# Order of squares, divisions and residuals in a two-layer hybrid decoder trunk

### What does this kernel compute?

```python
h = rms_norm(x, pre_mix_norm[i])
z = h @ w_in[i]
z_a, z_b, z_c, z_d = jnp.split(z, [3 * GW, 5 * GW, 7 * GW], axis=-1)
out_a = rms_norm(merge_heads(moba_attention(qa, ka, va)), out_norm_a[i])   # blocks of 256, top 3 and own
out_b = rms_norm(spatial_gating(z_b, ...), out_norm_b[i])                  # gMLP, chunks of 128
out_c = rms_norm(conformer_conv(z_c, ...), out_norm_c[i])                  # depthwise conv, width 31
out_d = merge_heads(rms_norm(diff_attention(...), diff_subln_g[i]) * (1.0 - lam_init))
y = jnp.concatenate([out_a, out_b, out_c, out_d], axis=-1) @ w_out[i]
x = x + rms_norm(y, post_mix_norm[i])
u = causal_dwconv(rms_norm(x, pre_ffn_norm[i]) @ w_up[i], ffn_conv_w[i], ffn_conv_b[i])   # width 3
g, val = jnp.split(u, 2, axis=-1)
f = (jax.nn.gelu(g) * val) @ w_down[i]                                     # d_ff 2816
x = x + rms_norm(f, post_ffn_norm[i])
gate = jax.nn.sigmoid(rms_norm(x, pe_gate_norm[i]) @ w_pe_gate[i])
x = x + gate * (p[i] @ w_pe_proj[i])
```

### Which lines change?

Three orders are changed, and no arithmetic. In the first pass the token xq of the next tile (eight squares on ScalarE, first layer only) moves behind K's and Q's projections of the present one. Within one attention step the tokens F1, F2 and diag are sorted to the end. In the dense half the residual pieces of tile 2 of w_out go one to a step instead of two, over eight steps, so that four of them fall into U of tile 0; those of tile 3 go from every second step, U 1 to U 15, to two of every three, U 6 to U 16, and the factor rsY of tile 3 goes from U 0 to U 5.

```diff
+        LAST_IN_STEP = ("F1", "F2", "diag")
...
             for t in range(NT):
+                first += [("p0", "a", 0, "k", t), ("proj", "a", 0, "k", t), ("p0", "a", 0, "q", t), ("proj", "a", 0, "q", t)]
                 if t + 1 < NT:
                     first += norm_x(t + 1, ("xq",))
-                first += [("p0", "a", 0, "k", t), ("proj", "a", 0, "k", t), ("p0", "a", 0, "q", t), ("proj", "a", 0, "q", t), ("rot", "a", 0, "k", t)]
+                first += [("rot", "a", 0, "k", t)]
                 first += [("v0", "a", 0, t), ("vp", "a", 0, t), ("rot", "a", 0, "q", t)]
...
-                body += slots[i]
+                body += sorted(slots[i], key=lambda tok: tok[0] in LAST_IN_STEP)
...
-                place(RESID, n0 + 4 + c // 2 if t < NT - 1 else STEP_OF["U", 0, 1 + 2 * c], ("o", t, c))
-            place(RSY, n0 + 4, ("o", t))
+                place(RESID, n0 + 4 + c // 2 if t < 2 else n0 + 4 + c if t == 2 else STEP_OF["U", 0, 6 + 3 * c // 2], ("o", t, c))
+            place(RSY, n0 + (4 if t < NT - 1 else 9), ("o", t))
```

### What does the profiler show before the change?

One profiled execution on the slowest core, in us unless ns is written; L12 is line 12 of the kernel. 1 busy time (PEld: TensorE's weight loads), 2 busy tenths in 40 slices (PEclk: granted clock), 3 DMA queues, 4 the chain that ended last, 5 costly groups with the idle time before them and its releaser, 6 DMA issues.

```text
span 2352.5 us, 40624 instructions; the slowest of 8 cores (2339.0 to 2352.5 us)
## 1 busy us (share of the span) xinstructions
PE 2128.1 (90%) x11344; PEld 992.8 (42%) x11344; DVE 1400.1 (60%) x2121; ACT 1417.7 (60%) x2234; POOL 958.9 (41%) x979
## 2 busy tenths in 40 slices
PE   4889888889899999999889898888899999999997
PEld 2534444434344444444345444444344443444443
DVE  4665626563875837566666563465458677374746
ACT  4647676886664637363454676778866465373623
POOL 3451403344762616262616333124376363161622
PEclk9999999999999999999999999999999999999999
DMA  7525353822264454443543345355214644544426
GB/s 175 135 39 91 61 80 59 124 75 81 89 175 137 141 164 148 140 147 114 150 140 59 57 72 90 59 91 95 94 41 146 172 143 150 159 144 142 137 84 192
DMA packets 68674, 270.12 MB, mean 115 GB/s; under 512 B 8336, under 2 KB 10128, under 8 KB 64816
## 3 DMA queue, kind: packets, MB, share of 16 engines
q1 hardware_dynamic: 55456, 210.30, 28.1%
q0 software_dynamic: 13008, 57.22, 16.5%
HBM read 305.83 MB, written 57.67 MB: 155 GB/s over the span
## 4 chain that ended last, share of the span: by engine, by line
PE 57%; issue 12%; POOL 10%; ACT 9%; DVE 7%; DMA 4%; SPq 0%; ACTq 0%; POOLq 0%; DVEq 0%
PE psp L1092 13%; PE psp L1102 11%; PE psp L903 6%; POOL yt L1866 6%; PE psp L922 5%; PE psp L972 4%; ACT P L1185 3%; PE psp L825 3%; PE psp L840 3%; POOL fT L1879 3%; PE psp L862 3%; PE psp L1113 2%; DVE tap L1700 2%; PE psp L1081 1%; DMA wgs<-wgt_s 1%
## 5 line engine op out<-in xcount | busy, mean ns | idle before, releaser
L1092 PE MATMUL psp<-hT_sb,wups 128*128 128x512 bf16 x2816 | 630.2, 380 | 24.3 <-DVE tap L1702 14.7
L1185 ACT ACTIVATE P<-psp 128x1024 bf16<-128x1024 f32 x480 | 415.9, 893 | 149.4 <-PE psp L903 77.1
L1092 PEld LDWEIGHTS psp<-hT_sb,wups 128*128 128x128 bf16 x2816 | 271.0, 98 | 369.0 <-issue 54.9
L1102 PE MATMUL psp<-fT,wdns 128*128 128x512 bf16 x1408 | 314.5, 379 | 10.2 <-DMA wdns<-wdn_s 6.6
L1700 DVE SCALAR_TENSOR_TENSOR tap<-psp,pv_sb,tap 128x511 f32<-128x511 f32 x352 | 262.6, 746 | 75.8 <-ACT tap L1400 63.0
L1400 ACT ACTIVATE tap<-psp,pv_sb 128x512 f32<-128x512 f32 x352 | 269.1, 775 | 37.0 <-PE psp L1092 34.4
L1702 DVE SCALAR_TENSOR_TENSOR tap<-psp,pv_sb,tap 128x510 f32<-128x510 f32 x352 | 263.3, 748 | 38.4 <-DVE tap L1700 2.3
L1326 ACT ACTIVATE sq<-psp 128x512 bf16<-128x512 f32 x128 | 76.1, 596 | 290.4 <-PE psp L1102 260.3
L1879 POOL TENSOR_TENSOR fT<-tap 128x512 bf16<-128x512 f32 x176 | 225.9, 1285 | 56.9 <-ACT tap L1405 49.0
L1692 DVE TENSOR_SCALAR yt<-psp,pv_sb 128x512 f32<-128x512 f32 x96 | 71.9, 749 | 276.6 <-ACT sq L1326 276.6
L1866 POOL TENSOR_TENSOR yt<-yt,rsY 128x512 f32<-128x512 f32 x128 | 169.9, 1333 | 117.8 <-ACT rsY L1331 117.8
(11 more groups left out here) (187 smaller groups left out, 3076.7 us busy)
## 6 DMA issues: line engine op xcount, KB each, us to landing
wups<-wup_s SPq DMA_DIRECT2D x176, 512.0 KB, 3.3
wdns<-wdn_s SPq DMA_DIRECT2D x64, 704.0 KB, 4.6
wup_s<-w_up POOLq DMA_DIRECT2D x44, 512.0 KB, 8.6
wgs<-wgt_s SPq DMA_DIRECT2D x32, 512.0 KB, 5.0
wdn_s<-w_down POOLq DMA_DIRECT2D x16, 704.0 KB, 12.8
ws<-w_in POOLq DMA_DIRECT2D x40, 256.0 KB, 7.0
xst<-xT SPq DMA_DIRECT2D x16, 512.0 KB, 11.8
x<-xT SPq DMA_DIRECT2D x4, 2048.0 KB, 9.6
```

What stands on the lines that cost most here:

```text
L1092: i = e.matmul(pair[:, gi, :], lhsT=wups[n % 3][:, kc, gi, :], rhs=hT[:, kc, sl(t)], start=kc == 0, stop=kc == 7)
L1102: i = e.matmul(bank, lhsT=wdns[n % 2][:, j, :], rhs=fT[:, j, :], start=j == 0, stop=j == NJ - 1)
L1185: e.activation(out=p_slot(st)[:, :, c0:512], in_=PS.of("s", l, *st)[:, :, c0:512], func=AF.Exp, scale=0.125 if st[0] == "a" else DSCALE).t ...
```

### How long did it take before?

| what | value |
|---|---|
| time, median of 3 runs | 2356.18 us (lowest 2353.92) |
| profiled execution, its own time | 2354.06 us |
| its span, slowest core | 2352.5 us (cores 2339.0 to 2352.5) |
| TensorE (PE) busy | 2128.1 us, 90% |
| ScalarE (ACT) busy | 1417.7 us, 60% |
| VectorE (DVE) busy | 1400.1 us, 60% |
| GpSimd (POOL) busy | 958.9 us, 41% |
| chain that ended last | PE 57%, issue 12%, POOL 10%, ACT 9%, DVE 7%, DMA 4% |

### What was expected?

The prediction took TensorE, busy for 90% of the span, as the bound. Its gains of 6 us (first pass), 4 us (attention) and 6 us (w_out to up projection) made 16 us off 2356.2, so 2340 us, range 2323 to 2355.

### Faster or slower?

Change in run time: -0.39%.

The changed kernel takes 2349.30 us (median of 18 runs) against 2357.74 us (18 runs of the kernel before beside it). The ratio is 0.9961, 95% interval 0.9951 to 0.9971: about 9 us, or 0.4%, faster. In some executions a die ran at a lower clock and the time was longer (5 of 18 before, 6 of 18 after, and cores 0 to 3 in the profiled execution of the sort alone); the medians hold all executions, the ratios and intervals leave these out. The profiled execution took 2351.92 us, near the top of the spread of the other twelve, so its rows show less than that gain: the mean span of its eight cores is 2341.7 us, against 2346.5 us before.

What follows compares the result with a forecast made beforehand.

Steps and rivals of the forecast that it cites:

- The start: First pass, first layer only: rotation and V run while the next x is still coming; about 6 us gained.
- the later tiles: First pass, tiles after the first: under 1 us gained in each, squares behind the second copy being the new limit.
- The attention steps: Attention, both layers: projection copies no longer wait behind a division, but exponentials may; net gain 2 us a layer, 4 us.
- the loss: Attention, both layers: ScalarE waits for the projection before dividing, delaying the next exponential; TensorE already waited 17.6 us for exponentials.
- From w_out to the up projection: Both layers: earlier writes of hT gain 4 us, moved residual work costs 1 us; net 3 us a layer, 6 us.
- The first sentence of the argument: Whole kernel: TensorE is busy for 90% of the span, so only its idle time can be won back.

### Why was the prediction right in its range and wrong in its parts?

**The outcome.** The change made the kernel 0.4% faster, 2349.30 us against 2357.74. The main cause of the gain is the first pass: with the squares moved alone, that pass is 7.7 us shorter in the trace, and no later stage changes length by more than 0.8 us. The main cause of its being so small is the sort in the attention steps, which run in four phases in each layer, named a0, d0, a1 and d1: in the changed kernel the first two phases of the two layers are 7.3 and 8.0 us shorter and the last two 9.5 and 8.5 us longer. With the sort kept out of the last two phases and all else as in the change, the kernel took 0.989 of before (0.9868 to 0.9913) instead of 0.9961 with the whole change; with the sort alone it took 1.0005 (0.9994 to 1.0016).

**The start: right, a little small.** The prediction said that the copies of K and Q waited on ScalarE behind squares whose x had not landed, and that the gain ends where the squares end: 5 us in the first tile, under 1 in each later one, 6 in all. The sum of the squares ran at 42.62 instead of 47.62, TensorE no longer stood for 5.72 us there, and with this part alone the pass became 7.7 us shorter. The term that was too small is that of the later tiles. Waits of TensorE in the first 110 us of the kernel before, slowest core (total us, times, longest):

```profile
PE psp L849 <- ACT zb L1165: 9.2, 3, 5.7
```

So the copies (zb) stopped it twice more, for 3.5 us together; after the change no such wait is left on the slowest core.

**The attention steps: wrong in size both ways, and in sign as a sum.** The forecast was a net gain of 2 us a layer. The step was: copies of a projection (zb) no longer stand behind a division, which gives back part of 5.5 us of waits a layer, and the divisions, now behind the projections, hold up some exponentials. Measured, the changed kernel's attention is 2.2 us longer in the first layer (194.3 + 204.4 against 201.6 + 194.9) and 0.5 us longer in the second. Three things went wrong in that step.

First, the gain was right in its mechanism and too small. It was read from a window that began at 175 us, where copies held TensorE for 5.5 us, and the largest stop lay just ahead of it. Timeline of core 4 of the kernel before, in the first phase:

```profile
149.42 1.28 ACT L1193 ACT_TABLE_LOAD   x1
150.72 1.28 ACT L1193 ACTIVATE lnd<-ocp 64x512 f32<-64x512 f32 x2
...
152.62 0.58 ACT L1165 ACTIVATE zb<-psp 128x512 bf16<-128x512 f32 x1
153.56 1.86 PE L840 MATMUL psp<-hT_sb,ws 128*128 128x512 bf16 x4 [4.29 <-ACT zb L1165]
```

and the same place after:

```profile
143.22 0.60 ACT L1168 ACTIVATE zb<-psp 128x512 bf16<-128x512 f32 x1
...
144.17 1.02 PE L843 MATMUL psp<-hT_sb,ws 128*128 128x512 bf16 x4 [1.16 <-ACT zb L1168]
```

Before, the copy stood behind a table load and a division, TensorE stood 4.29 us, and its next four matmuls took 1.86 us, at 1.2 GHz. After, the stop is 1.16 us and the four take 1.02 us, at 2.4 GHz. So a stop removed gave back its own length and the slow stretch behind it. Over a0 and d0 of the first layer on core 4, TensorE's waits for copies fell from 8.6 to 4.6 us at projections and from 3.4 to 1.4 at the taps of the convolution; its idle time fell by 5.9 us, and the faster clock gave 1.1 more.

Second, the loss was looked for at the exponentials, behind a ScalarE that was called nearly full (in a1 and d1 of the first layer it was busy for 158.69 of 195.30 us). TensorE's waits for them there are 12.5 us after and 12.5 us before on core 4:

```profile
PE psp L903 <- ACT P L1185: 12.5, 19, 2.0
```

That is the line of before; they did not grow. The stops that grew are those for rotations of a projection (t, 3.2 to 4.4 us and 1.5 to 2.3 us), for the factor of a norm (rsX, 1.1 to 3.0 us, while a stop of 1.3 us for zb just ahead of it went) and for the copy of a convolution's result (catT, none to 1.3 us). The one for rsX is 2.8 us with the old late order too, where nothing was lost, so by itself it is not the loss. Timeline of core 2 of the changed kernel, start of a1:

```profile
348.57 0.59 ACT L1139 ACTIVATE rsX<-psp 128x512 f32<-128x512 f32 x1
...
349.51 3.50 PE L843 MATMUL psp<-hT_sb,ws 128*128 128x512 bf16 x8 [3.00 <-ACT rsX L1139]
...
354.06 1.73 DVE L1461 TENSOR_TENSOR t<-zb,rope 128x512 f32<-128x512 bf16 x1 [6.65 <-ACT zb L1168]
...
355.70 1.40 DVE L1544 TENSOR_TENSOR catT<-ocp,lnd 64x512 bf16<-64x512 f32 x2
...
357.13 1.59 DVE L1581 TENSOR_SCALAR diag<-cmat_sb,pv_sb 128x128 bf16<-128x128 bf16 x4
358.64 1.28 DVE L1467 TENSOR_TENSOR t<-psp,rope 128x512 f32<-128x512 f32 x2
359.67 1.87 PE L865 MATMUL psp<-ws,hT_sb 128*128 128x128 bf16 x16 [4.38 <-DVE t L1467]
```

and of core 4 of the kernel with the sort kept out of the last two phases:

```profile
348.80 1.40 DVE L1544 TENSOR_TENSOR catT<-ocp,lnd 64x512 bf16<-64x512 f32 x2
...
349.71 1.89 PE L843 MATMUL psp<-hT_sb,ws 128*128 128x512 bf16 x8 [2.82 <-ACT rsX L1139]
...
355.41 0.73 DVE L1581 TENSOR_SCALAR diag<-cmat_sb,pv_sb 128x128 bf16<-128x128 bf16 x4
356.06 1.27 DVE L1467 TENSOR_TENSOR t<-psp,rope 128x512 f32<-128x512 f32 x2
357.09 1.13 PE L865 MATMUL psp<-ws,hT_sb 128*128 128x128 bf16 x16 [3.22 <-DVE t L1467]
```

In the old order VectorE's products (catT) run while TensorE waits for rsX. Put last, they run between the two halves of a rotation, with the diagonal matrices, and TensorE stands 4.38 us for it instead of 3.22.

Third, the forecast priced waits alone and left the clock out. The same eight matmuls take 3.50 us in the changed kernel and 1.89 us with the old order: one at 1.2 GHz, the other at 2.4 GHz. Over a1 and d1 of the first layer the granted clock falls from a mean of 0.98 to 0.95, and the same 956 matmuls keep TensorE busy 6.7 us longer; waits add 3.5 us. So the clock is about two thirds of the late loss on that core. It is also most of the rest that neither half of the sort shows: with only ScalarE's reciprocals last in those two phases they became 1.5 and 2.4 us longer in the two layers, with only VectorE's products last 3.2 and 2.6 us, with both 9.4 and 8.0 us. In the first layer TensorE had the half clock there for 6.8 us with the reciprocals last, for 8.5 us with the products last and for 18.3 us with both, against 4.7 us with neither. The Trainium skill, page "TensorE: Matmul & The Clock Gate", section "What's actually happening", says that a clock gate with the two states 1.2 and 2.4 GHz is set by how busy TensorE has been recently. The traces agree: 3.50 against 1.89 us for the same eight matmuls. On core 4 the clock fell six times in a1 and d1 of the changed kernel's first layer: behind the stops of 4.4, 2.3 and 1.3 us that the late order had lengthened or brought, behind the 3.0 us for rsX, and behind two stops that are as long in the kernel before, 2.3 us for squares and 2.0 us for exponentials. In the kernel before it fell twice, behind 3.2 us for the rotation and at those exponentials. What stays open is which stop brings a fall: after stops of 3.00 and 2.82 us for rsX the clock fell in one kernel and not in the other, so a single stop does not decide it. No run removed the falls while it kept the stops.

**From w_out to the up projection: right mechanism, under half the size.** The forecast was that with fewer residual pieces in those steps the writes of hT, the input of the up projection, come earlier, 4 us, less 1 us that the moved pieces cost in the up projection, in each layer. The writes did come earlier: the pair behind which VectorE's copy of a w_out result stood, the one that TensorE waited for, ran 2.76 us instead of 3.42 and was done before the last products of w_out, and the stop of 2.26 us at the first up product went. But the stop of 1.29 us for the next pair stayed, so the stretch became 2.9 us shorter in each layer, not 4. And the next stretch became longer by more than 1 us: by 1.6 and 3.6 us in the two layers. With this part alone it was 2.8 and 2.9 us shorter, then 1.1 and 2.0 us longer, and the kernel took 0.9992 of before (0.9981 to 1.0003), not told from no change.

**The sum.** 16 us were forecast and 9 came, inside the range. That it came out there is in part luck: the gain early in attention, larger than forecast, was eaten by a loss late in attention that the forecast had looked for elsewhere and made too small. 4 us were to come from these steps, and 2.7 us were lost (2.2 + 0.5). The first sentence of the argument, that only TensorE's idle time can be won back, was wrong as well: its busy time moved by 6.7 us in one stage, with the clock.

### What carries over to other kernels?

When one rule reorders many steps, read its gain phase by phase before keeping it everywhere: here the same sort of the divisions gave 7 to 8 us a layer in two phases of attention and took 8.5 to 9.5 us in the other two, and limiting it to the first two brought the kernel from 0.9961 to 0.989 of before. Putting late what TensorE does not need helps only if the engine that does it has an idle place later; if not, it lands in front of what TensorE needs next. And in a kernel that is 90% TensorE, price a stop as its length plus the slow matmuls that may follow, and look at the granted clock of the stage along with the waits.

### What did the hardware show that was not expected?

In a stretch of 205.5 us where TensorE never stood longer than 4.4 us at a time, the mean granted clock still fell to 0.95, while the kernel before, with 3.5 us less idle time in all, left it at 0.98. Two small delays, ScalarE's reciprocals last and VectorE's products last in two phases of attention, cost 1.5 and 3.2 us each and 9.4 us together in the first layer, where TensorE had the half clock for 6.8 and 8.5 us with one of them and for 18.3 us with both.
